# Attention scores masked and reduced by VectorE, weighing one piece earlier, in a transformer block on 8 cores

## The chip, the cores and the metric

The kernel runs on all 8 cores of one Trainium2 chip, each with its own 128 of the 1024 rows. The time is the device time of the slowest core, in microseconds (us), as the median of repeated executions. One more execution was recorded by the hardware profiler.

## The reference

One layer of a decoder on x (1024 rows of 1024):

```
x = x + 1/2 * SwiGLU_1(RMSNorm(x))
h = RMSNorm(x);  p = h @ W_in            # [B | C | v_c] and [q | k | v]
y_c = W_c_out(B * causal_depthwise_conv3(C * v_c))
y_a = W_a_out(sliding-window attention, window 128, sinks, 16 query heads, 2 key heads of 64)
x = x + W_out(g_c * y_c + g_a * y_a)     # g = sigmoid(h @ W_g + b_g)
x = x + 1/2 * SwiGLU_2(RMSNorm(x))
```

In the attention a block of 128 queries sees 256 keys (its own block and the one before). Scores outside the window are set to -1e30, the row maximum is taken over the 256 keys and the sink, and softmax follows.

## The kernel before

Every weight streams from HBM once, as 206 pieces of 128x1024 (0.52 MB), two to a slab, 103 slabs (101 of them by the loop at L289 to L306). SyncE (SP) issues them in order into 8 slots of the tile raw, each as soon as the slot's old slab has been read. From slab S_MORE on there are two further slots (tile more), which lie over attention tiles: that slab also waits for the last weighing (L303 to L305). S_MORE comes from WEIGH_AT (L113): 70 before.

Products of fp32 quality are made of rounded parts. ScalarE (ACT) rounds a piece to w_hi (L629, four pieces ahead), VectorE (DVE) makes the rest w_lo (L921, three ahead), and TensorE (PE) does hi·hi and lo·hi at L336 and L337, then hi·lo at L340. The pieces called whole (the convolution's C, v and B, and its output product) skip this and are multiplied as fp32 at L360.

All four engines follow one list of pieces. The first feed-forward is pieces 0 to 65, queries, keys and values 66 to 75, the mixed stage 76 to 115 (eight rounds m of C, v, gate, B, gate), the convolution's output 116 to 123, the attention's output 124 to 131, W_out 132 to 139, and the second feed-forward 140 to 205. Attention goes in four groups g of four heads, hung between pieces: SCORE_AT puts scores(g) before piece 85 + 8g, TURN_AT the transposes of the probabilities before 92 + 8g, WEIGH_AT the weighing before 96 + 8g.

One group runs so:

- PE scores (L468): per bank a mask product ident_r x mask_r (L479), which writes mask values into the bank, then four products that add q·k (L483, L484). Groups after the first wait until the exponentials before have read the banks.
- DVE maximum (L1130, one piece later): one reduction over the two banks (L1137), four 128x4 instructions (L1139 to L1142).
- ACT exps (L805, two pieces later): four exponentials from the banks to prob, each with its row sum (L812), and the sink's (L816).
- DVE inverse (L1144), at piece + 3, then GpSimd (POOL) normalize (L317), in place on prob.
- PE turn_probs (L487): eight transposes (through the helper at L374). For g > 0 it waits for normalized and for o_ready of the group before.
- ACT probs_hi_part (L823), DVE probs_lo_part (L1154), then PE weigh (L507), four matmuls of 512 columns.
- ACT o_hi_part (L829) at the piece of the weighing, DVE o_lo_part (L1162, L1165) one piece later; the last gives o_ready.

On ACT, attention(p) asks for exps, then probs_hi_part, then o_hi_part; on DVE for maximum, inverse, probs_lo_part, o_lo_part. On the same queues run the convolution's conv_u (L1116, L1117), tap0 (L802) and conv_taps (L1123, L1127).

Of the kernel before, what the change touches and what calls it, by code (L numbers as in the profile page):

```python
# [14 lines left out]
F32R = mybir.dt.float32r  # L15
I32 = mybir.dt.int32
ALU = mybir.AluOpType
ACT = mybir.ActivationFunctionType
AX_X = mybir.AxisListType.X

CORES = 8
P = 128
# [5 lines left out]
N = 512  # L28
# [4 lines left out]
GROUPS = 4  # L33
# [4 lines left out]
NEG = -1e30  # L38
# [4 lines left out]
PPC = KT * N // PIECE  # L43
# [31 lines left out]
UP2_BANKS = (2, 3, 0, 1)  # L75


T_ID, T_ONES, T_MASK, T_END = 0, P, 2 * P, 2 * P + 2 * 256
T_NORM = 0
T_TAP = T_NORM + 3 * KT  # L80
T_SINK = T_TAP + 3 * KT
# [27 lines left out]
S0, STEP = CONVP + 9, 8  # L109
SCORE_AT = {S0 + STEP * g: g for g in range(GROUPS)}  # L110
TURN_AT = {S0 + STEP * g + 7: g for g in range(GROUPS)}
WEIGH_AT = {S0 + STEP * g + 11: g for g in range(GROUPS)}
S_MORE = (max(WEIGH_AT) + AHEAD) // 2 + RAW  # L113


# [14 lines left out]
def block_program(nc, x_rows, first, pieces0, slabs, table, vectors, biases, out):  # L130
    with ExitStack() as ctx:
        def sb(name, shape, dt=F32):
            return ctx.enter_context(nc.sbuf_tensor(name, shape, dt))

        def sem(name):
            return ctx.enter_context(nc.semaphore(name))

        bank = ctx.enter_context(nc.psum_tensor("bank", [P, 8, N], F32))
# [5 lines left out]
        h = sb("h", [P, KT, 2, 2 * P], F32R)  # L144
# [8 lines left out]
        with nc.sbuf_tensor("more", [P, MORE, 2 * PIECE], F32) as more:  # L153
# [4 lines left out]
        k_hi = sb("k_hi", [P, 2, 2 * P], F32R)  # L158
        k_lo = sb("k_lo", [P, 2, 2 * P], F32R)
        val = sb("val", [P, 2, 4 * HD], F32R)  # L160
        ident_r = sb("ident_r", [P, P], F32R)
        mask_r = sb("mask_r", [P, N], F32R)
        sil = sb("sil", [P, 2, N])
        hid = sb("hid", [P, 2, N])
        prob = sb("prob", [P, 4, 256])
        junk = sb("junk", [P, N])
        cst = sb("cst", [P, T_END])
# [17 lines left out]
        ident, ones = cst[:, T_ID:T_ID + P], cst[:, T_ONES:T_ONES + P]  # L185
# [11 lines left out]
        table_landed, vec_landed = sem("table_landed"), sem("vec_landed")  # L197
# [1 line left out]
        stored = [sem(f"stored{i}") for i in range(2)]  # L199
        hi_made, lo_made = sem("hi_made"), sem("lo_made")  # L200
        multiplied = sem("multiplied")
        consts_rounded = sem("consts_rounded")
        h_hi_ready, h_ready = sem("h_hi_ready"), sem("h_ready")
        summed, var_ready, root_ready = sem("summed"), sem("var_ready"), sem("root_ready")
        factors_ready = sem("factors_ready")
# [9 lines left out]
        diag_made, rs_spread, rs2_ready = sem("diag_made"), sem("rs_spread"), sem("rs2_ready")  # L215
        h32_ready = sem("h32_ready")
        u_made, tap0_done, y_ready = sem("u_made"), sem("tap0_done"), sem("y_ready")
        scored, shifted, exps_done, probs_turned, probs_hi, probs_ready = (sem(s) for s in (
            "scored", "shifted", "exps_done", "probs_turned", "probs_hi", "probs_ready"))
        inverted, normalized, weighed, o_hi, o_ready = (sem(s) for s in (  # L220
# [56 lines left out]
        def group(g):  # L277

            return g % 2, 4 * (g // 2), g % 2
# [46 lines left out]
        def _(pe):  # L326
# [18 lines left out]
            for i in range(WARM):  # L345
                pe.matmul(bank[:, 7, :], k_lo[:, 0, 0:P], k_lo[:, :, :].rearrange("p a n -> p (a n)"), start=True,
                          stop=True)
# [120 lines left out]
            def scores(g):  # L468
                kv, t0, _ = group(g)
                q = (g2_hi, g2_lo)[kv]  # L470
                if g == 0:
                    pe.wait_ge(q_ready, 2)
                    pe.wait_ge(k_ready, 1)
                    pe.wait_ge(consts_rounded, 1)
                else:
                    pe.wait_ge(exps_done, g)
                for b in range(2):

                    pe.matmul(bank[:, b, :], ident_r[:, :], mask_r[:, :], start=True, stop=False)  # L479
                    for j in range(2):  # L480
                        dst = bank[:, b, j * 256:(j + 1) * 256]
                        cols = slice(Q0 + (t0 + 2 * b + j) * P, Q0 + (t0 + 2 * b + j + 1) * P)
                        pe.matmul(dst, q[:, cols], k_hi[:, kv, :], start=False, stop=False)  # L483
                        last = pe.matmul(dst, q[:, cols], k_lo[:, kv, :], start=False, stop=j == 1)  # L484
                last.then_inc(scored, 1)

            def turn_probs(g):  # L487
                pe.wait_ge(normalized, g + 1)
                if g:
                    pe.wait_ge(o_ready, g)  # L490
                else:
                    pe.wait_ge(rs2_ready, 1)
                for b in range(2):
                    for i in range(4):
                        last = turn(bank[:, 4 + b, i * P:(i + 1) * P],
                                    prob[:, i, b * P:(b + 1) * P])
                last.then_inc(probs_turned, 1)
# [14 lines left out]
            def between(p):  # L512
# [3 lines left out]
                if p in TURN_AT:  # L516
                    turn_probs(TURN_AT[p])
                if p in WEIGH_AT:
                    weigh(WEIGH_AT[p])

# [28 lines left out]
            for i in range(2 * PPC):  # L549
                between(YC + i)  # L550
                kk, c, j = i // PPC, i // 2 % 2, i % 2
# [47 lines left out]
            for c in range(2, CHUNKS):  # L599
# [4 lines left out]
                for i in range(PPC):  # L604
                    p = UP2 + c * PPC + i
# [5 lines left out]
            for hf in range(2):  # L611
                pe.wait_ge(hid_made, 3 * CHUNKS - 3 + hf)
                for i in range(HALF):
                    p = DOWN2 + hf * HALF + i
# [7 lines left out]
        def _(act):  # L622
# [51 lines left out]
            for k in range(4 * HEAD):  # L674
                i, cols = k // 2, slice(k % 2 * N, (k % 2 + 1) * N)
# [7 lines left out]
            for p in range(UP1, DOWN1):  # L683
                c, i = (p - UP1) // PPC, p % PPC
                if p in SILU_AT:
                    silu(0, SILU_AT[p], 0, 2, PPC * (SILU_AT[p] + 1) - 1)
                split_hi(p + AHEAD)
                if p == PPC - 1:
                    for b in range(2):
                        act.wait_ge(rows_landed[b], 16)  # L690
                        sum_squares(x[:, b, :], 0, 0, b, prob[:, :, :].rearrange("p a n -> p (a n)"))
                if p == 2 * PPC:
                    act.wait_ge(table_landed, 16)
                    nc.scalar.activation(ident_r[:, :], ident, ACT.Copy)
                    nc.scalar.activation(mask_r[:, :], cst[:, T_MASK:T_MASK + N], ACT.Copy).then_inc(consts_rounded, 1)
                if p in TURN1_AT:
                    hidden_hi(TURN1_AT[p], 0, 2)
                if p == PPC:

                    act.wait_ge(h_ready, KT)  # L700
# [9 lines left out]
            for p in range(DOWN1, QP):  # L710
                i = p - DOWN1
# [41 lines left out]
            for p in range(QP, CONVP):  # L753
                i = p - QP
# [50 lines left out]
            def exps(g):  # L805
                kv, t0, buf = group(g)
                act.wait_ge(shifted, g + 1)
                if g:
                    act.wait_ge(probs_turned, g)
                for i in range(4):  # L810
                    r = 2 * (t0 + i) + kv
                    nc.scalar.activation(prob[:, i, :],  # L812
                                         bank[:, i // 2, i % 2 * 256:(i % 2 + 1) * 256], ACT.Exp,
                                         bias=shift[:, buf, i:i + 1], scale=qk_rs[:, r:r + 1],
                                         accum_out=den[:, buf, i:i + 1])
                nc.scalar.activation(esink[:, buf, :], esink[:, buf, :], ACT.Exp).then_inc(exps_done, 1)  # L816
# [9 lines left out]
            def o_hi_part(g):  # L826
                kv, t0, _ = group(g)
                act.wait_ge(weighed, g + 1)
                nc.scalar.activation(g_hi[half[kv], O0 + t0 * P:O0 + (t0 + 4) * P], bank[half[kv], 4, :], ACT.Copy)\  # L829
                  .then_inc(o_hi, 1)  # L830

            def attention(p):
                if p - 2 in SCORE_AT:
                    exps(SCORE_AT[p - 2])
                if p in TURN_AT:
                    probs_hi_part(TURN_AT[p])
                if p in WEIGH_AT:
                    o_hi_part(WEIGH_AT[p])

            def sigmoid(c):  # L840
                act.wait_ge(gate_read, c + 1)
# [34 lines left out]
            for p in range(OUTP, UP2):  # L876
                i = p - OUTP
# [11 lines left out]
            for p in range(UP2, PIECES):  # L889
                i = p - UP2  # L890
# [12 lines left out]
        def _(dve):  # L903
            steps = [0]

            def settle(ins):

                steps[0] += 1
                ins.then_inc(dve_step, 1)
                dve.wait_ge(dve_step, steps[0])  # L910
# [94 lines left out]
            for p in range(UP1, DOWN1):  # L1005
                c, i = (p - UP1) // PPC, p % PPC
# [18 lines left out]
            for p in range(DOWN1, QP):  # L1025
                i = p - DOWN1
# [28 lines left out]
            for p in range(QP, CONVP):  # L1055
                i = p - QP
# [73 lines left out]
            def maximum(g):  # L1130

                kv, t0, buf = group(g)
                dve.wait_ge(scored, g + 1)
                m = mx[:, buf, :]
                r = qk_rs[:, 0:16].rearrange("p (t k) -> p t k", k=2)[:, t0:t0 + 4, kv]
                sink = vec[:, T_SINK:T_SINK + 16].rearrange("p (t k) -> p t k", k=2)[:, t0:t0 + 4, kv]
                settle(nc.vector.tensor_reduce(m, bank[:, 0:2, :].rearrange("p b (h k) -> p (b h) k", h=2), AX_X,  # L1137
                                               ALU.max))
                settle(nc.vector.tensor_tensor(m, m, r, ALU.mult))  # L1139
                settle(nc.vector.tensor_tensor(m, m, sink, ALU.max))  # L1140
                nc.vector.tensor_scalar(shift[:, buf, :], m, -1.0, None, ALU.mult)
                nc.vector.tensor_tensor(esink[:, buf, :], sink, m, ALU.subtract).then_inc(shifted, 1)  # L1142
# [25 lines left out]
            def attention(p):  # L1168
# [4 lines left out]
                if p - 1 in TURN_AT:  # L1173
                    probs_lo_part(TURN_AT[p - 1])
                if p - 1 in WEIGH_AT:
                    o_lo_part(WEIGH_AT[p - 1])
# [59 lines left out]
            for p in range(OUTP, UP2):  # L1236
                i = p - OUTP
# [13 lines left out]
            for p in range(UP2, PIECES):  # L1251
                i = p - UP2
# [101 lines left out]
```

## Time and profile before

| | |
|---|---|
| median of 3 runs | 430.41 us (430.11 to 430.44) |
| the profiled execution, its own time | 432.15 us |
| its span, slowest core (3) | 430.3 us |
| spans of cores 0 to 7 | 427.7, 428.2, 429.7, 430.3, 428.3, 428.1, 428.5, 428.0 us |
| busy: PE, DVE, ACT, POOL | 421.6, 296.5, 256.0, 9.4 us |
| HBM read | 111.58 MB |

The span runs from a core's first to its last instruction; the execution's own time has 1.8 us more around the longest span. Busy time overlaps between engines. PE is TensorE's matmuls, PEld its weight loads, SPq the queue of SyncE.

### The profile page before, as it was taken

Reading aid. Unit: us, or ns where it says so; the run is one execution under the profiler, and the core shown is the slowest. Engines: PE = TensorE matmul, PEld = TensorE weight load, DVE = VectorE, ACT = ScalarE, POOL = GpSimd, SP = SyncE. Lnnn points to the kernel's source line nnn. Section 1 sums busy time; section 2 is a strip of 40 time slices with the busy share of each in tenths; the row PEclk is TensorE's granted clock in tenths of the full one; section 3 lists DMA queues with packets and bytes.
Section 4 is the critical chain, followed back from the end, with each engine's and each line's share of the span. In section 5 each row is a group of like instructions: output and inputs, shape, how many; then the busy total and the mean of one; then the engine's idle time right before and its main releaser. Section 6 shows DMA issues by size and latency. Waiting matters only on the chain.

```text
span 430.3 us, 5783 instructions; the slowest of 8 cores (427.7 to 430.3 us)
## 1 busy us (share of the span) xinstructions
PE 421.6 (98%) x2101; PEld 347.6 (81%) x2101; DVE 296.5 (69%) x404; ACT 256.0 (59%) x374; POOL 9.4 (2%) x9
## 2 busy tenths in 40 slices
PE   7999999999999999999999999999999999999996
PEld 4678888888888888888899999896587788888875
DVE  2758555555555445546778686674799899999875
ACT  3758444554445435437855553464587998887753
POOL 0000000000000000000000120110000000000000
PEclk9999999999999999999999999999999999999999
DMA  7999999666668566564889999979999999999990
GB/s 208 319 327 343 329 330 327 204 174 180 179 174 250 176 206 196 164 194 160 195 266 292 286 294 263 289 229 290 268 279 329 340 329 340 342 340 339 328 341 35
DMA packets 16445, 112.48 MB, mean 261 GB/s; under 512 B 1952, under 2 KB 1952, under 8 KB 3488
## 3 DMA queue, kind: packets, MB, share of 16 engines
q1 hardware_dynamic: 15984, 111.03, 83.4%
q10 hardware_dynamic: 432, 1.08, 1.6%
q8 instruction: 17, 0.28, 0.2%
q14 instruction: 12, 0.10, 0.1%
HBM read 111.58 MB, written 0.52 MB: 260 GB/s over the span
## 4 chain that ended last, share of the span: by engine, by line
PE 78%; DMA 12%; DVE 4%; ACT 2%; SPq 2%; issue 1%; ACTq 0%; DVEq 0%
PE bank L340 20%; PE bank L336 20%; PE bank L337 20%; PE bank L360 12%; DMA raw<-w_slabs 12%; PE bank L374 3%; DVE w_lo L921 2%; ACT w_hi L629 1%; SPq L306 1%; PE bank L507 1%; DVE x L1019 1%; ACT h L744 1%; PE bank L484 0%; PE bank L483 0%; PE bank L479 0%
## 5 line engine op out<-in xcount | busy, mean ns | idle before, releaser
L921 DVE TENSOR_TENSOR w_lo<-raw,w_hi 128x1024 fp32r<-128x1024 f32 x158 | 191.0, 1234 | 49.2 <-ACT w_hi L629 48.0
L629 ACT ACTIVATE w_hi<-raw 128x1024 fp32r<-128x1024 f32 x154 | 160.0, 1058 | 92.5 <-PE bank L340 78.7
L336 PE MATMUL bank<-w_hi,h 128*128 128x512 f32 (+1 forms) x328 | 129.5, 397 | 2.8 <-DVE h L929 2.2
L337 PE MATMUL bank<-w_hi,h 128*128 128x512 f32 (+1 forms) x328 | 125.7, 385 | 0.0
L340 PE MATMUL bank<-w_lo,h 128*128 128x512 f32 (+1 forms) x328 | 92.0, 386 | 0.4 <-DVE w_lo L921 0.4
L336 PEld LDWEIGHTS bank<-w_hi,h 128*128 128x128 f32 x328 | 61.6, 188 | 16.6 <-DVE h L929 4.0
L340 PEld LDWEIGHTS bank<-w_lo,h 128*128 128x128 f32 x328 | 60.3, 188 | 14.3 <-DVE w_lo L921 2.0
L337 PEld LDWEIGHTS bank<-w_hi,h 128*128 128x128 f32 x328 | 61.7, 188 | 10.8
L336 PE MATMUL bank<-w_hi,g_hi 128*128 128x512 f32 x164 | 64.9, 395 | 0.0
L337 PE MATMUL bank<-w_hi,g_lo 128*128 128x512 f32 x164 | 63.9, 390 | 0.0
L340 PE MATMUL bank<-w_lo,g_hi 128*128 128x512 f32 x164 | 47.3, 391 | 0.1
L360 PEld LDWEIGHTS bank<-h,raw 128*128 128x128 f32 x384 | 45.5, 190 | 1.2
L360 PE MATMUL bank<-h,raw 128*128 128x130 f32 x384 | 46.1, 274 | 0.0
L340 PEld LDWEIGHTS bank<-w_lo,g_hi 128*128 128x128 f32 x164 | 30.6, 188 | 7.4 <-DVE w_lo L921 1.1
L336 PEld LDWEIGHTS bank<-w_hi,g_hi 128*128 128x128 f32 x164 | 30.8, 188 | 6.5 <-issue 0.2
L337 PEld LDWEIGHTS bank<-w_hi,g_lo 128*128 128x128 f32 x164 | 30.8, 188 | 6.5 <-issue 0.2
L994 DVE TENSOR_TENSOR g_lo<-bank,g_hi 128x512 fp32r<-128x512 f32 (+1 forms) x22 | 12.2, 554 | 18.8 <-ACT g_hi L666 18.8
L986 DVE SCALAR_TENSOR_TENSOR hid<-bank,rs,sil 128x256 f32<-128x256 f32 x33 | 14.9, 479 | 14.5 <-ACT sil L659 14.4
L659 ACT ACTIVATE sil<-bank,rs 128x256 f32<-128x256 f32 x33 | 14.4, 471 | 16.5 <-PE bank L340 14.1
L921 DVE TENSOR_TENSOR w_lo<-more,w_hi 128x1024 fp32r<-128x1024 f32 x16 | 19.1, 1216 | 0.9 <-ACT w_hi L629 0.9
L629 ACT ACTIVATE w_hi<-more 128x1024 fp32r<-128x1024 f32 x16 | 16.5, 1058 | 4.5 <-DMA more<-w_slabs 3.0
L802 ACT ACTIVATE cv<-cv,vec 128x128 f32<-128x128 f32 x8 | 3.2, 402 | 19.9 <-DVE cv L1117 19.9
(117 smaller groups left out, 250.8 us busy)
## 6 DMA issues: line engine op xcount, KB each, us to landing
raw<-w_slabs SPq DMA_DIRECT2D x93, 1024.0 KB, 9.3
more<-w_slabs SPq DMA_DIRECT2D x8, 1024.0 KB, 23.2
raw<-w_pieces SPq DMA_DIRECT2D x3, 768.0 KB, 11.0
x<-x_rows SPq DMA_DIRECT2D x2, 512.0 KB, 18.4
x<-biases ACTq DMA_DIRECT2D x2, 512.0 KB, 8.7
raw<-first SPq DMA_DIRECT2D x2, 384.0 KB, 6.0
out<-x SPq DMA_DIRECT2D x2, 256.0 KB, 4.0
cst<-table SPq DMA_DIRECT2D x1, 384.0 KB, 19.1
```

The lines of the kernel that those rows point to most:

```text
L306: sp.dma_start(raw_slab(s), slabs[s - HEAD]).then_inc(raw_landed[slot], 16)
L336: pe.matmul(dst, hi, w_hi[:, slot, cols], start=first, stop=False)
L337: pe.matmul(dst, lo, w_hi[:, slot, cols], start=False, stop=False)
L340: last = pe.matmul(dst, hi, w_lo[:, slot, cols], start=False, stop=stop)
L360: last = pe.matmul(dst, stationary, moving, start=first, stop=stop)
L374: return pe.transpose(dst, src, ident)
L507: last = pe.matmul(bank[:, 4, :], val[:, b, kv * P:(kv + 1) * P], probs[:, PT0 + b * N:PT0 + (b + 1) * N], start=b == 0 and probs is g2_hi ...
L629: nc.scalar.activation(w_hi[:, ring(p), :], raw_piece(p), ACT.Copy).then_inc(hi_made, 1)
L659: nc.scalar.activation(sil[:, c % 2, b * HC:(b + 1) * HC], src, ACT.Silu, scale=rs[:, stage, own:own + 1]).then_inc(silu_done, 1)
L921: nc.vector.tensor_tensor(lo, raw_piece(p), hi, ALU.subtract).then_inc(lo_made, 1)
L986: nc.vector.scalar_tensor_tensor(out=hid[:, c % 2, b * HC:(b + 1) * HC], in0=src, scalar=rs[:, stage, own:own + 1], in1=sil[:, c % 2, b * ...
L994: nc.vector.tensor_tensor(lo[:, start:start + w], bank[:, 4 + c % 2, 0:w], hi[:, start:start + w].bitcast(F32), ALU.subtract).then_inc(hid ...
```

## The change

VectorE adds the mask and takes the row maximum in one instruction for each head, tensor_tensor_reduce. It reads the scores from the bank and the mask from the table in SBUF, writes the masked scores to prob, and gives the maximum through its accumulator output. The eight mask products, ident_r, mask_r and their two roundings on ACT go, and the table that is loaded shrinks from 768 to 512 columns. The exponentials read prob in place of the banks. The wait for the transposes of the group before moves from ACT to DVE. The weighing moves from before piece 96 + 8g to before 95 + 8g, with its o_hi_part and o_lo_part, and o_hi_part now comes ahead of the exponentials of the next group in ACT's order. By L113, S_MORE becomes 69.

```diff
-T_ID, T_ONES, T_MASK, T_END = 0, P, 2 * P, 2 * P + 2 * 256
+T_ID, T_ONES, T_MASK, T_END = 0, P, 2 * P, 2 * P + 256
...
-WEIGH_AT = {S0 + STEP * g + 11: g for g in range(GROUPS)}
+WEIGH_AT = {S0 + STEP * g + 10: g for g in range(GROUPS)}
...
-                    pe.wait_ge(consts_rounded, 1)
                 else:
-                    pe.wait_ge(exps_done, g)
+                    pe.wait_ge(masked, g)
                 for b in range(2):
-
-                    pe.matmul(bank[:, b, :], ident_r[:, :], mask_r[:, :], start=True, stop=False)
                     for j in range(2):
...
-                        pe.matmul(dst, q[:, cols], k_hi[:, kv, :], start=False, stop=False)
-                        last = pe.matmul(dst, q[:, cols], k_lo[:, kv, :], start=False, stop=j == 1)
+                        pe.matmul(dst, q[:, cols], k_hi[:, kv, :], start=True, stop=False)
+                        last = pe.matmul(dst, q[:, cols], k_lo[:, kv, :], start=False, stop=True)
...
-                if p == 2 * PPC:
-                    act.wait_ge(table_landed, 16)
-                    nc.scalar.activation(ident_r[:, :], ident, ACT.Copy)
-                    nc.scalar.activation(mask_r[:, :], cst[:, T_MASK:T_MASK + N], ACT.Copy).then_inc(consts_rounded, 1)
...
-                if g:
-                    act.wait_ge(probs_turned, g)
                 for i in range(4):
                     r = 2 * (t0 + i) + kv
-                    nc.scalar.activation(prob[:, i, :],
-                                         bank[:, i // 2, i % 2 * 256:(i % 2 + 1) * 256], ACT.Exp,
+                    nc.scalar.activation(prob[:, i, :], prob[:, i, :], ACT.Exp,
...
             def attention(p):
+                if p in WEIGH_AT:
+                    o_hi_part(WEIGH_AT[p])
                 if p - 2 in SCORE_AT:
                     exps(SCORE_AT[p - 2])
                 if p in TURN_AT:
                     probs_hi_part(TURN_AT[p])
-                if p in WEIGH_AT:
-                    o_hi_part(WEIGH_AT[p])
...
-                settle(nc.vector.tensor_reduce(m, bank[:, 0:2, :].rearrange("p b (h k) -> p (b h) k", h=2), AX_X,
-                                               ALU.max))
+                if g == 0:
+                    dve.wait_ge(table_landed, 16)
+                else:
+
+                    dve.wait_ge(probs_turned, g)
+                for i in range(4):
+                    last = nc.vector.tensor_tensor_reduce(
+                        out=prob[:, i, :], in0=bank[:, i // 2, i % 2 * 256:(i % 2 + 1) * 256],
+                        in1=cst[:, T_MASK:T_MASK + 256], scale=1.0, scalar=2 * NEG, op0=ALU.add, op1=ALU.max,
+                        accum_out=m[:, i:i + 1])
+                last.then_inc(masked, 1)
+                dve.wait_ge(masked, g + 1)
```

## Rows read from the trace of the kernel before

**Rows 1.** The page, part 1: busy time and share of the span of each engine.

```profile
PE 421.6 (98%) x2101; PEld 347.6 (81%) x2101; DVE 296.5 (69%) x404; ACT 256.0 (59%) x374; POOL 9.4 (2%) x9
```

**Rows 2.** Windows, core 3: PE, PEld, DVE, ACT, POOL busy (instructions), clock, DMA share, GB/s.

```profile
231.00:297.00 66.00, 65.60 (x461) 59.51 (x460) 46.60 (x92) 34.36 (x72) 8.65 (x4) 1.00 0.96 279
385.00:405.00 20.00, 20.00 (x92) 16.44 (x92) 17.76 (x20) 14.54 (x19) 0.00 (x0) 1.00 1.00 337
```

**Rows 3.** Timeline of PE in scores(1): start us, us, line, operation, tiles.

```profile
247.25 0.40 PE L479 MATMUL bank<-mask_r,ident_r 128*128 128x512 f32 x1
247.48 0.28 PE L483 MATMUL bank<-k_hi,g_lo 128*128 128x256 f32 x1
```

**Rows 4.** Timeline of PE around turn_probs(1) and turn_probs(2).

```profile
258.39 1.95 PE L360 MATMUL bank<-h,raw 128*128 128x130 f32 x16
260.18 1.04 PE L374 MATMUL bank<-cst,prob 128*128 128x128 f32 x8
...
272.92 3.75 PE L360 MATMUL bank<-h,raw 128*128 128x130 f32 x32
277.07 1.06 PE L374 MATMUL bank<-cst,prob 128*128 128x128 f32 x8 [0.40 <-DVE g_lo L1165]
```

**Rows 5.** Timeline of DVE ahead of turn_probs(2).

```profile
271.27 0.18 DVE L1148 RECIPROCAL rden<-den 128x4 f32<-128x4 f32 x1
272.02 2.48 DVE L921 TENSOR_TENSOR w_lo<-raw,w_hi 128x1024 fp32r<-128x1024 f32 x1 [0.57 <-ACT w_hi L629]
...
276.24 0.68 DVE L1165 TENSOR_TENSOR g_lo<-bank,g_lo 64x512 fp32r<-64x512 f32 x1
```

**Rows 6.** Prices, by line: duration ns min/median/max; the fourth from the page, part 5.

```profile
L1137 DVE TENSOR_REDUCE mx<-bank x4: 1214/1215/1217, 234.8 to 284.0; 128x4 f32<-128x1024 f32 x4
...
L1154 DVE TENSOR_TENSOR g_lo<-bank,g_hi x8: 679/682/692, 247.3 to 295.3; 128x512 fp32r<-128x512 f32 x8
...
L812 ACT ACTIVATION_READ_ACCUMULATOR prob<-bank,shift,qk_rs x16: 192/198/207, 237.2 to 288.0; 128x1 f32 x16
...
L986 DVE SCALAR_TENSOR_TENSOR hid<-bank,rs,sil 128x256 f32<-128x256 f32 x33 | 14.9, 479 | 14.5 <-ACT sil L659 14.4
```

**Rows 7.** Timeline, group 0: POOL's normalize, PE's turn_probs.

```profile
239.59 1.89 POOL L317 TENSOR_TENSOR prob<-prob,rden 128x1024 f32<-128x1024 f32 x1 [238.33 <-DVE rden L1148]
...
243.88 1.04 PE L374 MATMUL bank<-cst,prob 128*128 128x128 f32 x8
```

**Rows 8.** Timeline of PE, ACT and DVE around the weighings of groups 0 and 1.

```profile
251.06 0.47 PE L336 MATMUL bank<-w_hi,h 128*128 128x512 f32 x1
...
267.35 0.47 PE L336 MATMUL bank<-w_hi,h 128*128 128x512 f32 x1
...
250.46 0.56 ACT L812 ACTIVATE prob<-bank,shift,qk_rs 128x256 f32<-128x256 f32 x1 [1.64 <-DVE esink L1142]
...
261.88 1.29 DVE L1154 TENSOR_TENSOR g_lo<-bank,g_hi 128x512 fp32r<-128x512 f32 x2 [0.37 <-ACT g_hi L823]
```

**Rows 9.** Tail: a wait of core 3 from 385 us; core 0's matmuls of L340.

```profile
PEld bank L340 <- DVE w_lo L921: 1.1, 3, 0.5
...
L340 PE MATMUL bank<-w_lo,g_hi x31: 388/389/389, 403.7 to 424.1; 128*128 128x512 f32 x31
```

**Rows 10.** SP: its waits (200 to 330 us), issues of slabs 68 and 69, landing before and after 309.

```profile
SPq L298 <- PE bank L360: 67.2, 16, 8.2
...
305.35 0.33 SPq L306 DMA_DIRECT2D raw<-w_slabs  x1
...
308.78 0.33 SPq L306 DMA_DIRECT2D raw<-w_slabs  x1
...
DMA to landing us min/median/max: 6.7/7.4/8.4
...
DMA to landing us min/median/max: 8.4/22.2/27.3
```

**Rows 11.** Chain that ended last, core 3's start.

```profile
8.34 22.72 DMA raw<-w_slabs
```

More of the change, by code:

```diff
@@ L160, in block_program @@
         val = sb("val", [P, 2, 4 * HD], F32R)
-        ident_r = sb("ident_r", [P, P], F32R)
-        mask_r = sb("mask_r", [P, N], F32R)
         sil = sb("sil", [P, 2, N])
@@ L201, in block_program @@
         multiplied = sem("multiplied")
-        consts_rounded = sem("consts_rounded")
         h_hi_ready, h_ready = sem("h_hi_ready"), sem("h_ready")
@@ L217, in block_program @@
         u_made, tap0_done, y_ready = sem("u_made"), sem("tap0_done"), sem("y_ready")
+        masked = sem("masked")
         scored, shifted, exps_done, probs_turned, probs_hi, probs_ready = (sem(s) for s in (
@@ L1337 @@
         consts = np.ascontiguousarray(
-            np.concatenate([np.eye(P), np.ones((P, P)), mask, mask], axis=1).astype(np.float32))
+            np.concatenate([np.eye(P), np.ones((P, P)), mask], axis=1).astype(np.float32))
         x_rows = np.ascontiguousarray(rows[c:c + 2])
```

## The prediction

> **What bounds the kernel now.** I read the busy shares first. PE is busy 98% of the span, no other engine over 69% [rows 1], so a microsecond counts if PE is spared it, or if it is one in which PE waits. Next come the windows: in the mixed stage, 231 to 297 us, where all the attention lies but its last weighing, PE is busy 65.60 of 66.00 us at full clock, DVE 46.60 and ACT 34.36 [rows 2]. So VectorE has some 19 us of room there, PE none. The DMA engines show a share of 0.96 there too, but at 279 GB/s, where the same engines move 337 in the tail [rows 2]; and SP spends 67.2 us waiting for PE's whole pieces to free a slot [rows 10]. I read that as a stream which is held to PE's pace, not one that holds PE.
>
> Then the places where PE waits. PE's own timeline shows one stall in this stage. Before turn_probs(1), 16 matmuls of L360 are followed by the transposes after 1.79 us (258.39 to 260.18). Before turn_probs(2), 32 take 4.15 us (272.92 to 277.07), where twice 1.79 is 3.58 [rows 4]: a stall of 0.57 us, put down to L1165, the end of o_lo_part(1). DVE's timeline says why that was late [rows 5]: inverse(2) ended at 271.45, then a w_lo took 2.48 us, the taps followed, and o_lo_part(1) came last.
>
> Last the tail. On core 3 three weight loads wait 1.1 us for w_lo, behind late slabs (a matmul starts 0.7 us later for it in all). On core 0 no matmul of L340 is longer than 389 ns [rows 9]: its PE never starves. So the end is PE's own work on the usual core, and within a microsecond of the stream.
>
> **The change, part by part.**
>
> *Mask products.* Eight go. From the second mask to the product behind it is 0.23 us (247.25 to 247.48) [rows 3]. All eight have the same form: 8 x 0.23 = 1.84 us off PE, in a stage where PE is the bound. The start flags cost nothing.
>
> *The stall at turn_probs(2).* o_hi_part(1) and o_lo_part(1) move a piece forward, and o_hi_part now stands ahead of exps(2). On DVE, o_lo_part(1) then comes at piece 104, right behind inverse(2), and the w_lo of piece 108, the taps and y come behind it. Inverse(2) ends near 270.4 (below), o_lo_part(1) takes 1.4 us, so o_ready comes at about 271.8; PE, 1.41 us earlier for three groups of masks, wants it at 275.1. The stall goes: 0.57 us. Late next is the normalize of the same group: 1.89 us on POOL [rows 7] from about 270.6, done by 272.5, with 2.6 us to spare. The w_lo of 108 now ends at 273 to 274.2 and is needed at about 276.
>
> *Weighing a piece earlier.* Same four matmuls, 0.93 us of PE. It needs probs_lo_part: for group 1 done at 263.2, and PE comes to the new place, piece 103, at 267.35 - 1.41 = 265.9 [rows 8]. Its cost is on ACT: exps(g+1) now queues behind a wait for PE. For exps(2): tap0 ahead of it already waits for the same v piece, weighing ends at 266.9, o_hi_part at 267.6, exps end at 270.0. For exps(1) it is a real delay: they started at 250.46; now weigh(0) starts at 251.06 - 0.94 = 250.1 [rows 8], ends at 251.1, o_hi_part at 251.9, and exps, 2.3 us long, end at 254.2. Normalize then ends at 256.7, or 257.8 were it to take 1.1 more, as it once did; the transposes are due at 260.18 - 0.94 = 259.2. Covered by at least 1.5 us. If that cover were gone, it would be a stall of the difference.
>
> *Mask and maximum on DVE.* Not in this trace, so bounded. Below: the bank's 512 columns cost L1154 682 ns, and 0.60 from start to start of a pair; half of the columns with the same fixed part gives 0.34 for a head. Above: an add and a separate maximum, at 479 ns for the add (L986, 128x256 from a bank and SBUF, two operations) and 1215/4 = 304 ns for the maximum, plus 198 ns for the accumulator if it costs as on ACT: 0.98 [rows 6]. I take 0.48, the price of L986, the nearest row in shape and operands. 4 x 0.48 = 1.92 in place of 1.215: 0.7 us more per group, 2.8 in all, on DVE, which has 19 us free. What counts is the chain to turn_probs. For group 0 the normalize ends at 241.48 and the transposes start at 243.88: 2.4 us of slack [rows 7], and masks before both shift them alike. 0.7 leaves 1.7. Group 3 stands nearly so, with 2.3. The rule that speaks against this edit stands in the Trainium skill, "VectorE: DVE Perf Modes", section "Two Vector instructions with no wait between them": an instruction that also gives out its accumulator is in fact two, with an accumulator read behind it. Eight instructions a group rather than four; no DVE row of this trace has one. By that rule alone, with the 198 ns of ACT's row, a head costs 0.68, the chain of group 0 keeps 0.9 us of its slack, and the sum stays.
>
> *Exponentials from SBUF.* Same count and columns; hidden as above. *Scores wait for masked*: earlier than exps_done, and not waited for before either. *The DVE wait for probs_turned*: turn_probs(g-1) is ahead of scores(g) on PE, so it has passed whenever scored has. *ACT's two roundings* of constants: under a microsecond near 38 us, beside idle time, nothing.
>
> *The loads.* The table is 0.131 MB smaller and stands ahead of slab 4 in SP's queue. At 337 GB/s that is 0.39 us earlier for the slabs behind. Core 3 was held by one of them (8.34 to 31.06) [rows 11]; a usual core wasn't. So 0 to 0.4, by core. S_MORE becomes 69: slab 69 no longer waits for piece 123. It can go right behind slab 68, at 305.35 + 0.35, where it went at 308.78, 3.1 us later [rows 10]. From there the stream is backlogged (landing median 22.2 us against 7.4) [rows 10]. A slab of 1.05 MB at 337 GB/s takes 3.1 us and at 279 takes 3.8, so filling the queue two slabs sooner wins 1 to 2 us of landing on top of PE's shift. That is what the tail needs: PE comes 2.4 us earlier, the data 3.5 or more. It is worth nothing by itself on a core whose PE doesn't starve, and up to 0.7 on core 3.
>
> *Sum.* 1.84 + 0.57 = 2.41 us on every core; up to 3.5 on a core like 3 (0.4 at the start, 0.7 in the tail). The profiled execution took 432.15, its span 430.3 with 1.8 around it: 432.15 - 3.0 = 429.1, because core 2 (429.7) would then be about level with core 3. The median of the runs, 430.41, is 1.7 below the profiled time, so their slowest core was about like the usual ones, and I take 2.41 and 0.1 of the 0.4: **427.9 us**.
>
> **The rivals.**
>
> *A. The stream doesn't follow.* The DMA share of 0.96 [rows 2] may mean that 279 GB/s is all there is in this stage. Then the slabs land as before, PE comes to the tail 2.5 us early and waits for them. What is left is the margin that cores other than 3 have now and what S_MORE gives, 0 to 1 us together, so 430.41 - 0.7 = 429.7. Against it: SP's waits for PE, and landing at 7.4 us where a backlog shows 22.2 [rows 10]. Chance 0.14.
>
> *B. The new instruction is dear, and it ends slower.* Place: maximum(g), ahead of exps(g), ahead of normalize and turn_probs. With a price c per head the group's chain grows by 4c - 1.215. PE begins to stall for group 0 at c = 0.9 and for group 3 at about the same, for group 1 at 1.2, and each stalls 4 us for every us of c beyond. At c = 1.2 groups 0 and 3 cost 1.2 + 1.3 = 2.5 us and the change is worth nothing; from there it is slower, at c = 1.4 by 2.5 us (2.0 + 0.8 + 2.1 - 2.4): 432.9. It takes more than my upper bound of 0.98, so a walk over the 256 columns more than once. For it: no row has this instruction. Chance 0.11, of which 0.02 is a price near 1, still faster.
>
> *C. The stall moves.* With exps behind the weighing, or w_lo behind o_lo_part, some PE wait of up to 0.6 us takes the place of the 0.57 removed: 428.5. DVE's order at pieces 103 to 108 is tight and w_lo took 2.48 where it usually takes 1.23 [rows 5]. The Trainium skill, "SBUF — State Buffer", section "Who interferes with whom", says that a DVE instruction with two SBUF inputs contends with GpSimd's reads and one with a single SBUF input doesn't; by that rule, o_lo_part beside the normalize costs its plain time, as I took it, and w_lo starts when POOL is nearly done. Chance 0.11.
>
> *D. More than the sum.* The slowest core is one like 3 in the usual runs too, and gets all: 426.9. Chance 0.06.
>
> **How the numbers follow.** The forecast has 0.58. About 0.2% (0.9 us) is what a measurement of this kernel can tell from no change. Faster: 0.58, with C, D, 0.02 of B and 0.03 of A: 0.80. Same: the rest of A, 0.11. Slower: 0.09, from B. The range goes from 426.8 (D) to 429.6: it takes in C, the forecast with a head at 0.98 (group 0 and 3 stall 0.3 each), and just reaches A; what it leaves out is most of A and B, about 0.2.
>
> **What the profile would show.** No L479; PE's scores at 1.0 us a group instead of 1.5. The new instruction at 0.35 to 0.98 us a head, 0.48 as taken. No wait of L374 for L1165 or for POOL before piece 108. Slab 69 issued within 0.5 us of slab 68. PE at the first piece of the attention's output 2.5 us earlier, and the last matmul as much. I am wrong if L374 waits for POOL, if PE waits for w_lo in the tail on most cores (A), or if c is above 0.9.

## The result and the profile after

The changed kernel takes 427.5 us (median of 6 runs, 427.31 to 428.55), against 430.27 for the kernel before beside it (430.09 to 430.89). The ratio is 0.9937, with an interval of 0.9927 to 0.9947, which is 2.3 to 3.1 us. The forecast was 427.9 with 426.8 to 429.6. In the profiled execution the spans are 425.3 to 426.8 us, the longest on core 6; rows without a core number are of the slowest core of their execution, 3 before and 6 after. In some executions the cores of one die or both are granted a lower clock and take longer: the ratios leave these out, the medians do not.

To see where the time went I cut PE's timeline at two waits that every core has in both kernels: a weight product that waits for w_lo near 206 us (keys and values), and the transposes of the second half-block near 330 us. Between them lies all that the change touches on PE. Core 0 before:

```profile
206.37 0.73 PE L340 MATMUL bank<-w_lo,h 128*128 128x512 f32 x2 [0.35 <-DVE w_lo L921]
...
332.32 0.66 PE L374 MATMUL bank<-cst,x 128*128 128x128 f32 x4 [0.58 <-DVE x L1019]
```

and core 0 after:

```profile
206.43 0.73 PE L338 MATMUL bank<-w_lo,h 128*128 128x512 f32 x2 [0.36 <-DVE w_lo L909]
...
329.99 0.66 PE L372 MATMUL bank<-cst,x 128*128 128x128 f32 x4 [0.58 <-DVE x L1007]
```

That is 125.95 us before and 123.56 after. I call this distance **the stretch**. By the same two rows on each of the 8 cores it has a median of 125.96 before (125.94 to 125.99) and 123.55 after (123.54 to 123.56): 2.41 us less. The cores agree within 0.05 us, where whole executions scatter by a microsecond, so the experiments below are read by the stretch first, as its median over the 8 cores. Behind it, from those transposes to the start of the last matmul, most cores take 91.74 to 91.79 us in both kernels; two don't, core 3 with 92.50 and core 6 with 92.12 before; after, none differs.

The timeline of PE after, core 6, where scores(1) was [rows 3], and at turn_probs(2) [rows 4]:

```profile
245.54 0.37 PE L478 MATMUL bank<-k_hi,g_lo 128*128 128x256 f32 x1
245.74 0.28 PE L479 MATMUL bank<-k_lo,g_lo 128*128 128x256 f32 x1
...
246.57 0.40 PE L334 MATMUL bank<-w_hi,h 128*128 128x512 f32 x1
...
271.11 3.75 PE L358 MATMUL bank<-h,raw 128*128 128x130 f32 x32
274.69 1.04 PE L372 MATMUL bank<-cst,prob 128*128 128x128 f32 x8
275.48 0.47 PE L334 MATMUL bank<-w_hi,h 128*128 128x512 f32 x1
```

The scores of a group take 1.03 us (245.54 to 246.57) with no mask product. The 32 matmuls of L358 are followed by the transposes after 3.58 us, exactly twice 1.79: the stall is gone.

The new instruction, by its line (duration ns min/median/max), and the exponentials:

```profile
L1131 DVE CUSTOM_DVE_ANT_0 prob<-bank,cst x16: 411/418/421, 233.9 to 282.6; 128x256 f32<-128x256 f32 x16
L1131 DVE DVE_READ_ACCUMULATOR2_ANT mx<- x16: 79/82/85, 234.2 to 282.9; 128x1 f32 x16
...
L801 ACT ACTIVATE prob<-prob,shift,qk_rs x16: 584/590/602, 236.0 to 285.5; 128x256 f32<-128x256 f32 x16
```

and how the first two of four run in a row, in DVE's timeline:

```profile
233.88 0.41 DVE L1131 CUSTOM_DVE_ANT_0 prob<-bank,cst 128x256 f32<-128x256 f32 x1
234.22 0.08 DVE L1131 DVE_READ_ACCUMULATOR2_ANT mx<- 128x1 f32 x1
234.22 0.42 DVE L1131 CUSTOM_DVE_ANT_0 prob<-bank,cst 128x256 f32<-128x256 f32 x1
```

A head costs 0.34 us from start to start, my lower bound, and its accumulator read lies beside the next head. The four and their last read end 1.45 us after the first start, against 1.215 for the reduction [rows 6]: 0.24 us more per group, not 0.7.

The exponentials in ACT's timeline, two from the bank before and two from SBUF after:

```profile
237.27 0.55 ACT L812 ACTIVATE prob<-bank,shift,qk_rs 128x256 f32<-128x256 f32 x1
...
237.81 0.56 ACT L812 ACTIVATE prob<-bank,shift,qk_rs 128x256 f32<-128x256 f32 x1
```

```profile
237.22 0.59 ACT L801 ACTIVATE prob<-prob,shift,qk_rs 128x256 f32<-128x256 f32 x1
...
237.80 0.59 ACT L801 ACTIVATE prob<-prob,shift,qk_rs 128x256 f32<-128x256 f32 x1
```

The chain at turn_probs(2) on DVE, where [rows 5] stood before:

```profile
270.38 0.18 DVE L1146 RECIPROCAL rden<-den 128x4 f32<-128x4 f32 x1
270.59 0.69 DVE L1160 TENSOR_TENSOR g_lo<-bank,g_hi 64x512 fp32r<-64x512 f32 x1
271.32 0.68 DVE L1163 TENSOR_TENSOR g_lo<-bank,g_lo 64x512 fp32r<-64x512 f32 x1
272.03 1.58 DVE L909 TENSOR_TENSOR w_lo<-raw,w_hi 128x1024 fp32r<-128x1024 f32 x1
...
274.50 0.74 DVE L1180 SCALAR_TENSOR_TENSOR hid<-bank,rs,x 128x512 f32<-128x512 f32 x1
```

o_lo_part(1) follows the reciprocal at once and is done at 272.0, 2.7 us before the transposes. The normalize of the same group ends at 272.53, 2.2 us before them. The last row is gate(2), which reads the gate's bank 7, and I hadn't followed it. It ends at 275.24, and piece 108, which writes that bank, began on PE at 275.48. There, not at normalize, stood the next wait, 0.24 us away.

SP after, around slabs 68 to 70:

```profile
302.48 0.33 SPq L304 DMA_DIRECT2D raw<-w_slabs  x1
302.86 0.90 SPq L304 DMA_DIRECT2D more<-w_slabs  x2
```

Slab 69 went 0.38 us behind slab 68, where it was 3.43 us behind [rows 10].

### The profile page after: what moved, and what is told of

Read it like the earlier page. It is cut to its first block, busy times and chain, and to the rows that moved or that the text cites. A ratio compares the mean times of both kernels' runs of the same rounds, so it can differ in the third digit from the quotient of the medians.

```text
span 426.8 us, 5794 instructions; the slowest of 8 cores (425.3 to 426.8 us)
## 1 busy us (share of the span) xinstructions
PE 418.1 (98%) x2093; PEld 346.2 (81%) x2093; DVE 296.4 (69%) x432; ACT 257.1 (60%) x372; POOL 8.3 (2%) x9
## 3 DMA queue, kind: packets, MB, share of 16 engines
q10 hardware_dynamic: 432, 1.08, 1.5%
## 4 chain that ended last, share of the span: by engine, by line
PE 93%; DVE 2%; DMA 2%; ACT 2%; issue 1%; SPq 0%; ACTq 0%; DVEq 0%
PE bank L334 25%; PE bank L338 25%; PE bank L335 25%; PE bank L358 13%; PE bank L372 3%; DMA raw<-w_pieces 2%; PE bank L502 1%; DVE w_lo L909 1%; ACT h L735 1%; DVE h L917 1%; DVE x L1007 0%; ACT w_hi L624 0%; PE bank L479 0%; PE bank L478 0%; ACT h L627 0%
## 5 line engine op out<-in xcount | busy, mean ns | idle before, releaser
L358 PEld LDWEIGHTS bank<-h,raw 128*128 128x128 f32 x384 | 45.4, 190 | 1.1
L358 PE MATMUL bank<-h,raw 128*128 128x130 f32 x384 | 45.9, 274 | 0.0
```

Source lines behind the costliest of these rows:

```text
L358: last = pe.matmul(dst, stationary, moving, start=first, stop=stop)
```

## The experiments

Each time stands beside runs of the kernel before on the same chip. The dearer instruction (its first two kernels) and the table's size ran on one chip, the rest on another. The first slab, which is issued ahead of all that the edits touch, lands at a median over the cores of 17.6 to 17.7 us in the four traces of the former and at 18.1 to 18.6 in the seven of the latter, so whole times and landings are compared only within a chip. The stretch is the same on both.

**The weighing alone, and the masks alone.** The first is the kernel before with this:

```diff
-WEIGH_AT = {S0 + STEP * g + 11: g for g in range(GROUPS)}
+WEIGH_AT = {S0 + STEP * g + 10: g for g in range(GROUPS)}
...
             def attention(p):
+                if p in WEIGH_AT:
+                    o_hi_part(WEIGH_AT[p])
                 if p - 2 in SCORE_AT:
                     exps(SCORE_AT[p - 2])
                 if p in TURN_AT:
                     probs_hi_part(TURN_AT[p])
-                if p in WEIGH_AT:
-                    o_hi_part(WEIGH_AT[p])
```

> The kernel before with the weighing moved alone (one piece earlier, o_hi_part ahead of the exponentials, S_MORE 69); the mask products stay. My theory: only the stall ahead of turn_probs(2) goes, 0.57 us of PE, so 429.7 us against 430.27, and the last slab lands earlier by 2 us or more. Rival, most of the gain comes from the slots that open earlier and from the move, and the masks are hidden: 428 us or less.

430.95 us against 431.6, ratio 0.9979 (0.9965 to 0.9993). The stretch is 125.38 us, 0.58 shorter, and PE waits for nothing in the mixed stage. Its two ends on core 0:

```profile
207.56 0.73 PE L340 MATMUL bank<-w_lo,h 128*128 128x512 f32 x2 [0.37 <-DVE w_lo L921]
332.93 0.66 PE L374 MATMUL bank<-cst,x 128*128 128x128 f32 x4 [0.58 <-DVE x L1019]
```

On cores 2 and 7 the tail is 0.8 and 0.6 us longer than usual, so the profiled execution as a whole shows little of the 0.58. The last slab lands at a median of 418.9 us over the cores, where the trace before has 419.7: 0.8 us earlier, by traces which may be from two chips, where the expectation had 2 us or more. That part isn't borne out.

The second is the changed kernel with the same lines reversed, so that WEIGH_AT, ACT's order and S_MORE (70) are as before.

> The changed kernel with the weighing, o_hi_part and S_MORE (70) as before; only mask and maximum are on VectorE. My theory: 8 x 0.23 = 1.84 us off PE in the mixed stage, the stall of 0.57 us at turn_probs(2) is there still, 428.3 to 428.5 us. Rival, the stall grows to eat what the masks gave, since the chain through exps(2), w_lo, taps and o_lo_part is not on PE: stall over 1 us, 429 us or more.

429.7 us against 431.6, ratio 0.9954 (0.9935 to 0.9973), which of 430.27 is 428.3. The stretch is 124.29 us, 1.67 shorter. Its two ends on core 0, then PE's waits from 260 to 280 us (total, times, longest) and DVE's timeline, both on core 7:

```profile
207.01 0.73 PE L338 MATMUL bank<-w_lo,h 128*128 128x512 f32 x2 [0.32 <-DVE w_lo L909]
331.27 0.55 PE L372 MATMUL bank<-cst,x 128*128 128x128 f32 x3 [0.58 <-DVE x L1007]
```

```profile
PE bank L372 <- DVE g_lo L1163: 0.6, 1, 0.6
```

```profile
269.71 0.18 DVE L1146 RECIPROCAL rden<-den 128x4 f32<-128x4 f32 x1
270.46 2.48 DVE L909 TENSOR_TENSOR w_lo<-raw,w_hi 128x1024 fp32r<-128x1024 f32 x1 [0.57 <-ACT w_hi L624]
...
274.68 0.68 DVE L1163 TENSOR_TENSOR g_lo<-bank,g_lo 64x512 fp32r<-64x512 f32 x1
```

The stall is put down to the same instruction, behind the same w_lo of 2.48 us, and has grown: 0.4 in the profile's column before [rows 4], 0.6 here. The stretches say by how much. With both parts it is 123.55, so on top of the weighing the masks are worth 125.38 - 123.55 = 1.83 us, as forecast (1.84), and alone they give 1.67, because the stall grows by 0.16 when PE comes earlier and the chain doesn't. The weighing is worth 0.58 by itself and 124.29 - 123.55 = 0.74 on top of the masks. What both expectations say of PE holds; the rival that the stall eats the gain is true for 0.16 us of 1.84.

**The order on ACT.** The changed kernel with o_hi_part behind exps again:

```diff
-                if p in WEIGH_AT:
-                    o_hi_part(WEIGH_AT[p])
                 if p - 2 in SCORE_AT:
                     exps(SCORE_AT[p - 2])
                 if p in TURN_AT:
                     probs_hi_part(TURN_AT[p])
+                if p in WEIGH_AT:
+                    o_hi_part(WEIGH_AT[p])
```

> The changed kernel with ACT's old order alone: exps of the next group ahead of o_hi_part. My theory: the piece counts, not the order. o_lo_part(1) follows inverse(2) on DVE either way, o_hi_part(1) comes some 2.3 us later and o_ready(1) at most 1 us later, with over 2 us to spare, so no stall and 427.5 us within 0.3. Rival: the order is what removes the stall, and 0.4 to 0.6 us come back at turn_probs(2).

The stretch is 123.55 us, the same. (The whole: 428.9 against 431.6, ratio 0.9929, 0.9906 to 0.9952.) The piece removed the stall; the order is worth nothing here. o_ready(1) came 0.57 us earlier than in the changed kernel, not up to 1 us later: with the exponentials first, inverse(2), which stands ahead of o_lo_part(1) on DVE, is earlier too.

**The two further slots.** The changed kernel with S_MORE at 70:

```diff
-S_MORE = (max(WEIGH_AT) + AHEAD) // 2 + RAW
+S_MORE = (max(WEIGH_AT) + 1 + AHEAD) // 2 + RAW
```

> The changed kernel with S_MORE held at 70. My theory: PE does not starve in the tail on a usual core, so the time is the same within 0.2 us, while the last slab lands 1 to 2 us later than with 69. Rival: with PE 2.4 us ahead the stream is late without the earlier slots, PE waits for w_lo in the tail, 0.5 to 1.5 us slower.

The stretch is 123.56 us. The whole is 429.22 against 431.6, ratio 0.9943 (0.9923 to 0.9964), which can't be told from the order experiment's beside it. Six cores have the tail of 91.73 to 91.79, core 7 0.2 more and core 4 0.8 more. Core 4's waits from 385 us:

```profile
ACT w_hi L624 <- DMA raw<-w_slabs: 8.1, 7, 1.6
...
PEld bank L338 <- DVE w_lo L909: 0.9, 3, 0.5
```

That is the pattern of core 3 before [rows 9]. But with S_MORE at 69 the order experiment had one such core too, with 93.07, so a late stream on some core comes with either value. On a usual core the slots are worth nothing, as expected; how much they are worth for the slowest core these runs don't tell. The landing doesn't show them either: the last slab lands at a median of 416.8 us here and of 416.9 in the order experiment, the same kernel but for ACT's order, with S_MORE at 69. The 1 to 2 us that 70 was to cost the stream are not there.

**A dearer instruction.** To test the cover that rival B rests on, I put reductions that nothing reads ahead of the four new instructions, one in the first kernel and three in the second:

```diff
+        pad = sb("pad", [P, GROUPS, 3, 4])
...
+                for i in range(1):
+                    nc.vector.tensor_reduce(pad[:, g, i, :], bank[:, 0:2, :].rearrange("p b (h k) -> p (b h) k", h=2),
+                                            AX_X, ALU.max)
                 for i in range(4):
                     last = nc.vector.tensor_tensor_reduce(
```

> The changed kernel with one more reduction over the two banks (1.2 us) ahead of the four new instructions of each group, as if a head cost 0.64 us and not 0.34. My theory of the cover: normalize ends 1.99 us ahead of the transposes in group 0 and 1.52 us in group 3 of the changed kernel, so PE still never waits and its time from the keys to the second feed-forward stays within 0.1 us; same total. Rival: the later w_lo and convolution steps on VectorE stop PE before normalize does, 0.3 us or more.

428.66 us against 430.81, ratio 0.996 (0.9948 to 0.9973), and a stretch of 124.53 us: 0.98 longer than the changed kernel's. My theory, no change within 0.1 us, missed. PE's timeline on core 0, and DVE's:

```profile
273.07 1.04 PE L373 MATMUL bank<-cst,prob 128*128 128x128 f32 x8
274.80 0.50 PE L335 MATMUL bank<-w_hi,h 128*128 128x512 f32 x1 [0.70 <-DVE hid L1184]
```

```profile
273.80 0.29 DVE L1116 TENSOR_TENSOR y<-bank,cv 128x128 f32<-128x128 f32 x1
274.01 0.74 DVE L1184 SCALAR_TENSOR_TENSOR hid<-bank,rs,x 128x512 f32<-128x512 f32 x1
```

The transposes came on time. The wait is one step on, at piece 108, for gate(2): the 0.24 us that the profile after shows there, plus 0.98, is the 1.2 us that was added.

> The changed kernel with three more reductions per group (3.5 us), as if a head cost 1.2 us. By rival B's cover as now measured PE waits for normalize 1.5 us in group 0 and 2.0 us in group 3 and not in groups 1 and 2, whose exponentials stand behind the weighing anyway: 3.5 us slower than the changed kernel, so about 1 us slower than before. Rival: VectorE has the room and only part shows, under 1.5 us.

Of four runs two took 437.08 and 437.19 us and two 451.11 and 455.7, against 430.81 for the kernel before, so no ratio is given. In the profiled one, of 437.08, the spans are 433.9 to 435.2. The stretch is 132.6 us (132.4 to 133.6, for here the cores differ), 9.0 longer than the changed kernel's. Far more than 3.5. PE's waits from 225 to 320 us, core 5:

```profile
PE bank L373 <- POOL prob L316: 3.8, 3, 2.2
PE bank L335 <- DVE hid L1184: 1.6, 1, 1.6
```

and its timeline and two windows (us, PE busy, granted clock):

```profile
277.87 1.09 PE L373 MATMUL bank<-cst,prob 128*128 128x128 f32 x8 [2.15 <-POOL prob L316]
280.58 0.79 PE L335 MATMUL bank<-w_hi,h 128*128 128x512 f32 x1 [1.62 <-DVE hid L1184]
281.18 0.63 PE L336 MATMUL bank<-w_hi,h 128*128 128x512 f32 x1
```

```profile
276.00:280.00 4.00, 1.09 (x8) 0.96 0.98 311
280.00:284.00 4.00, 3.42 (x10) 0.50 0.18 59
```

The wait in group 2 is the largest, where I had expected none, and bank 7 adds 1.6. ACT's timeline says why group 2 is late: tap0, which stands ahead of exps(2), waited for conv_u (L1106), and conv_u stands behind maximum(2) on DVE.

```profile
271.85 0.40 ACT L794 ACTIVATE cv<-cv,vec 128x128 f32<-128x128 f32 x1 [8.65 <-DVE cv L1106]
```

From the second wait on PE's clock was granted at 0.50, which is 1.2 GHz, and matmuls of 512 columns went every 0.42 us, where 0.23 is usual. On core 1 it had fallen before the second wait, right behind the first (wait and two windows of that core):

```profile
277.66 1.92 PE L373 MATMUL bank<-cst,prob 128*128 128x128 f32 x8 [2.15 <-POOL prob L316]
```

```profile
276.00:277.70 1.70, 0.04 (x1) 1.00 1.06 337
277.80:279.50 1.70, 1.70 (x8) 0.50 0.95 308
```

**The gate's bank read earlier.** If gate(2) is what stops PE in those two kernels, taking it one piece earlier on DVE, ahead of the w_lo of 108, must help. The same edit in both, and in the changed kernel itself:

```diff
+                if GATE_AT.get(p + 1) == 2:
+                    gate(2)
                 weights(p)
...
-                if p in GATE_AT:
+                if p in GATE_AT and GATE_AT[p] != 2:
                     gate(GATE_AT[p])
```

> e5_one_more_pass with the read of the gate's bank, gate(2) on VectorE, one piece earlier: ahead of the w_lo of piece 108, the taps and y. My theory from the trace of e5: PE waited 0.97 us because piece 108 writes bank 7 and gate(2), which frees it, stood last in VectorE's queue behind all that. So the stall goes, and PE's mixed stage is 1.0 us shorter than in e5, 123.3 us from the first product of keys and values to the half-block transposes. Rival: VectorE is simply behind, and the w_lo of 108 stops PE by as much.

Ratio 0.9958 (0.9941 to 0.9975), 429.62 us against 431.22, with one core (7) 1.2 us late in the tail. The wait at piece 108 is gone and the stretch is 124.07 us: 0.46 less than with the gate's old place, not 1.0. On core 0 the rest shows as this, from 280 to 295 us:

```profile
PE bank L373 <- POOL prob L316: 0.3, 1, 0.3
```

So the cause of the stall at piece 108 is shown, and behind it stood a second, at turn_probs(3). Its cover of 1.52 us in the changed kernel should have left 0.4 after 1.14 more. It didn't, because the delays of two groups add up: the extra pass of group 2 had already pushed the probs_lo_part and w_lo that stand ahead of maximum(3) on DVE. The extra reduction of group 3 began at 281.04 on core 0, where the changed kernel's maximum(3) began at 280.19.

> e6_three_more_passes with gate(2) one piece earlier. My theory: only the wait of piece 108 for the bank (1.6 us on PE) goes or shrinks; the waits for normalize in groups 0 and 2 (1.4 and 2.2 us) stay. If PE's clock fell in e6 because two long waits stood together, it stays at full speed here and 1.5 us more come back: 3 us less than e6 in all. Rival: the clock falls after the wait for normalize alone.

438.55 us against 431.22, ratio 1.0162 (1.0136 to 1.0188). The stretch was to be 3 us shorter than without the gate's move and is not: 133.6 to 133.8 us on five cores and 132.0 to 132.1 on three, against 132.4 to 133.6. The wait for the bank went, but PE's waits for normalize still come to 6.5 us on five of the cores, with 3.1 the longest (group 3, 0.4 without the gate's move), and to 5.3 on the other three, with 2.2 the longest. The granted clock fell on every core all the same: on the five about the end of the wait of 3.1, to a mean of 0.88 from 290 to 304 us; on cores 1, 6 and 7 behind the wait of 2.2, to means of 0.92, 0.87 and 0.96 from 270 to 282. Of my two guesses the one that the clock needs both waits is out, as core 1 above shows too.

> The changed kernel with gate(2) one piece earlier. My theory: its bank was free 0.2 us before PE wanted it, so there is nothing to win: the same time within 0.2 us and a mixed stage of 123.3 us. Rival: it costs, because VectorE waits for PE's piece 105 ahead of the w_lo of 108.

429.37 us against 431.22, ratio 0.9948 (0.9929 to 0.9967), and a stretch of 123.56 us. Nothing to win, as expected: 0.24 us of cover is enough when nothing else moves. (The 123.3 us that two expectations name are below the changed kernel's own 123.55; what this one forecast is no change.) Cores 4 and 6 were late in the tail, by 0.6 and 0.4 us.

**The table's size.** The changed kernel with 768 columns again, and with the mask's 256 loaded behind slab 19:

```diff
-T_ID, T_ONES, T_MASK, T_END = 0, P, 2 * P, 2 * P + 256
+T_ID, T_ONES, T_MASK, T_END = 0, P, 2 * P, 2 * P + 2 * 256
...
-            np.concatenate([np.eye(P), np.ones((P, P)), mask], axis=1).astype(np.float32))
+            np.concatenate([np.eye(P), np.ones((P, P)), mask, mask], axis=1).astype(np.float32))
```

```diff
-                    sp.dma_start(cst[:, :], table).then_inc(table_landed, 16)
+                    sp.dma_start(cst[:, 0:T_MASK], table[:, 0:T_MASK]).then_inc(table_landed, 16)
+                if s == 20:
+                    sp.dma_start(cst[:, T_MASK:T_END], table[:, T_MASK:T_END]).then_inc(mask_landed, 16)
...
-                    dve.wait_ge(table_landed, 16)
+                    dve.wait_ge(mask_landed, 16)
```

> The changed kernel with the table at 768 columns again, 0.131 MB more ahead of slab 4. My theory: the slabs at the start land 0.39 us later; PE waits near 30 us only on some cores, so the time of the slowest core is 0 to 0.4 us longer, and the mixed stage is the same. Rival: the start has slack everywhere, nothing moves.

> The changed kernel with the mask's 256 columns loaded behind slab 19 and not ahead of slab 4. My theory: the slabs at the start land another 0.39 us earlier, 0 to 0.4 us less on a core that waits near 30 us, nothing on the others; 427.3 us. Rival: one more small load on the queue costs as much as it gives, no difference.

428.03 and 428.01 us against 430.81, ratios 0.9942 (0.9927 to 0.9957) and 0.9945 (0.9927 to 0.9963), and both stretches are 123.55 us. No difference can be told, between them or from the changed kernel. One core in each still had PE wait 1.2 us near 31 us. The landing itself does move: the four slabs behind the table land at medians of 28.8, 32.0, 35.2 and 38.2 us with 768 columns and of 28.3, 31.1, 34.2 and 37.2 with 256, 0.5 to 1.1 earlier for 0.262 MB less (0.78 by the forecast's rate), and the slab ahead of it at 21.2 and 21.3. Whether that shortens the time of a core that waits stays open: these runs scatter by more than it.

## Why the prediction was right, and where it missed

- **Mask products, 1.84 us.** Measured 1.83, as the difference of two stretches. PE was the bound, and a spared microsecond came through whole.
- **The stall at turn_probs(2), 0.57 us.** Gone; the move alone gave 0.58. On top of the masks it gave 0.74, since they had made the stall longer. I had added the parts as if they were independent, and they are not. The sum is right all the same, because the stall goes whole: what it would have grown to doesn't count then. 0.58 + 1.83 and 1.67 + 0.74 are both 2.41.
- **What is late next.** This step failed. I named the normalize of group 2, with 2.6 us to spare (it had 2.2), and w_lo of 108. Nearer than either was gate(2), with 0.24 us, behind the same w_lo, taps and y on DVE that I had followed; the kernels with one more reduction show it. The prediction held because nothing used up that 0.24.
- **The price of the new instruction.** I took 0.48 us a head, and it is 0.34, my lower bound. The row for it was L1154 (half of the columns, same fixed part), not L986: in a chain the distance of starts counts, not the duration, which is 0.42. The accumulator read is there, as the Trainium skill says ("VectorE: DVE Perf Modes", "Two Vector instructions with no wait between them"), and takes 82 ns, not ACT's 198, beside the next head.
- **Exponentials from SBUF.** Not free: from start to start 0.584 us against 0.541 from the bank, 43 ns each, and 2.54 against 2.39 for the five of a group, 0.16 us. The Trainium skill, "VectorE: DVE Perf Modes", section "The TRN2 errata — SBUF-src ops pay a fixed extra latency per instruction", gives ScalarE 224 cycles from SBUF and 172 from PSUM at 1.2 GHz, an estimate of 43 ns. The trace agrees by the distance of starts, while the durations, 590 and 562 ns, differ by 28. No wait of ACT hides this, for its waits come ahead of the exponentials: the 0.16 us is added to each chain to turn_probs, and PE doesn't wait because the cover is larger.
- **Moving o_hi_part ahead of exps.** Its cost was covered, as worked out (exps(1) ended at 253.9 on core 6, whose stretch begins 0.44 us before that of core 3; I had 254.2 by core 3, so it was 0.1 late). That it was needed, the prediction didn't claim, and the order experiment shows that it isn't.
- **Loads.** Slab 69 went when forecast. No core starved in the tail after, so rival A is out. That the slots did it is not shown: in the other traces cores with a tail 0.3 us or more too long appear with either value, and only on the one chip. That filling the queue two slabs sooner wins 1 to 2 us of landing missed: the last slab lands at 416.9 with 69 and at 416.8 with 70.
- **Rival B's threshold** was wrong. I had each group by its own cover and break-even at 1.2 us a head. With three added reductions (about that price) the profiled spans are 434 to 435, 8 us above the changed kernel's. Three things were left out: bank 7, delays that carry from group 2 into group 3 (and in group 2 from maximum through conv_u and tap0 into exps, where I had only the wait for PE's v piece), and the clock.
- **From 2.41 to the whole.** The medians differ by 2.77 us, with 2.41 inside the interval. The stretch explains 2.41; the rest, if real, lies in the start and the tail of the slowest core. So it is in the two profiled executions: core 3 before and core 6 after differ by 3.5 us in span, of which 2.4 is the stretch, 0.44 the time before it and 0.7 the tail. Whether the change gave these last two stays open; the first slab, which it doesn't touch, already landed at 18.0 us before and 17.6 after.

## What to carry to other kernels

Where an engine is busy 98% of the time, price what you take off it by the distance of starts in its own timeline; here all of it came through, 1.83 us of 1.84. A stall put down to another engine grows as the bound engine gets faster, so each edit is worth more on top of the other (0.74 and 1.83) than by itself (0.58 and 1.67). Before calling a chain covered, list every reader that frees a bank or buffer behind it on the same queue: the nearest wait is often not the one that you are moving, and covers of successive rounds are not independent.

## What was not expected of the hardware

PE's granted clock fell to 0.50 for some microseconds, on every core, in the two kernels with three more reductions. With the gate's bank read late it fell within the wait of 1.62 us for it, or up to 0.2 us behind, on six cores, and ahead of that wait, up to 0.3 us behind the one of 2.15 us, on cores 1 and 7. With that bank read early it fell 0.2 to 1.4 us behind the wait of 2.15 us on three cores and from 0.2 us before to 1.0 us behind the end of the one of 3.1 us on five. Why some cores lost it at the first long wait and others not until the next, nothing here shows. The waits of 1.24 us in group 0 of the same kernels, and waits of 0.3 to 0.7 us in the others, left it at 1.00.

VectorE's w_lo subtraction (both inputs in SBUF) and GpSimd's normalize delay each other, and whichever starts second pays. A w_lo that starts 0.42 to 1.61 us behind the start of a normalize ends 1.08 us after the normalize does, in all 280 such pairs of the 13 traces: it took 2.48 us in group 2 before, 1.58 after. Behind the end of a normalize it takes 1.22. Started first, or together with it, it takes 1.23 and the normalize 2.98 in place of 1.89, in group 1 of the kernel before:

```profile
253.83 1.23 DVE L921 TENSOR_TENSOR w_lo<-raw,w_hi 128x1024 fp32r<-128x1024 f32 x1
...
253.83 2.98 POOL L317 TENSOR_TENSOR prob<-prob,rden 128x1024 f32<-128x1024 f32 x1 [12.35 <-DVE rden L1148]
```

That normalize ends 1.75 us after the w_lo. In both orders the second ends its own plain duration less 0.14 us after the first (1.22 and 1.08, 1.89 and 1.75), as if it did nearly all its work then. The two instructions of o_lo_part, which read one input from a bank, kept their 0.65 to 0.69 us beside a normalize.
